# One core's inference step: loads, splits and turns of five stages put in another order

### Which function is being tuned?

```
def hybrid_layer(x, p, ...):
    xn = rms_norm(x, norm_mix)
    h, gate_b_in, gate_c_in, u, gate_a, gate_s = jnp.split(xn @ w_in, SPLITS, axis=-1)
    conv_y, new_conv_buf = causal_dwconv(gate_c_in * h, conv_buf, conv_a_w, conv_a_b)
    z_a = (gate_b_in * conv_y) @ w_out_a
    ssm_y, new_re, new_im = s5_mimo(u, s_re, s_im, ...)
    ssm_y = jax.nn.gelu(ssm_y)
    z_b = (ssm_y @ w_glu_a) * jax.nn.sigmoid(ssm_y @ w_glu_b)
    x = x + (jax.nn.sigmoid(gate_a) * z_a + jax.nn.sigmoid(gate_s) * z_b) @ w_o
    up_a, up_b = jnp.split(rms_norm(x, norm_ffn) @ w_up, 2, axis=-1)
    up_a, new_ffn_buf = causal_dwconv(up_a, ffn_buf, ffn_conv_w, ffn_conv_b)
    x = x + (jax.nn.gelu(up_a) * up_b) @ w_down
    x = x + jax.nn.sigmoid(rms_norm(x, norm_ple) @ w_ple_gate) * (p @ w_ple)
    return x, ...                
```

### Which lines change?

1. The start. TensorE turns the identity, into a PSUM bank that nothing reads (keep_busy): 14 times ahead of x's first part, 7 times behind it, 12 times ahead of the first chunk. The load of the second weight tile goes behind loads of small tensors and behind a wait for x's third part. The turn of the roots, which stood behind chunk (0, 2), goes into it ahead of its sixth weight tile; the sample's turn stays behind.
2. The SSM. scan_samples goes behind the conv of the third tile on VectorE. On SP the first two loads for the next stage go ahead of states_turn(0), the other two ahead by a state. The outputs run in the order YO: (0,0), (0,1), (1,0), (1,1), (0,2), (0,3), (1,2), (1,3), then q = 2 and 3. ScalarE's split of a weight tile comes ahead of the first evictions.
3. The output product. ScalarE's hi and GpSimd's lo run for tile n + 2 instead of n + 1, ahead of the square of n. p's turns come behind products 2, 4, 6 (before: 2, 3, 4), and PLW is made in two halves. The first half's roots are spread one product earlier.
4. The up product's start. For f = 0 VectorE makes second and third ahead of the weight sums of f = 1, b_late behind them. ScalarE makes first_quarter ahead of up_hi(1, 1), and GpSimd's first sums wait until f = 0 is done.
5. From up to down. SP's t_store goes a pair earlier, to the odd f of the same pair. The first w_loads, g_load and g_store are put in another order, and the semaphores of the first weight pairs change; on VectorE three low parts of the down product change place with evictions.

The core of the diff:

```diff
-            load(1, tiles_of(win, IN_U + 1))
...
+            sp.wait_ge(s_x[2], 16)
+            load(1, tiles_of(win, IN_U + 1))
...
+            gate_load(0, 0, 0)
+            out_load(0, 0, 0)
             states_turn(0)
-            gate_load(0, 0, 0)
+            gate_load(1, 0, 1)
             states_turn(1)
-            out_load(0, 0, 0)
...
-            for f in range(FT):
+            for f in range(FT - 1):
                 if f:
                     g_store(f - 1)
                 if f + 2 < FT:
                     up_load(f + 2)
-                if f >= 3 and f % 2:
-                    t_store((f - 3) // 2)
-                if f % 2 == 0:
+                if f % 2:
+                    t_store(f // 2)
+                else:
                     t_load(f // 2)
...
             w_load(0)
             w_load(1)
             t_store(KD - 1)
+            sp.wait_ge(s_gs, 16 * (FT - 5))
+            sp.wait_ge(s_up, 7 * (FT - 1) + 1)
+            g_load(GA16[:, 0:12:2, :], KD, 6, 0, s_ga[0])
             w_load(2)
             w_load(3)
-            sp.wait_ge(s_gs, 16 * (FT - 1))
...
+            g_store(FT - 2)
             sp.wait_ge(s_up, 7 * (FT - 1) + 2)
-            g_load(GA16[:, 1:9:2, :], KD + 6, 4, 0, s_ga[0])
             g_load(GA16[:, 11:16:2, :], 0, 3, 0, s_gb)
             g_load(GA16[:, 12:15:2, :], 3, 2, 0, s_gb)
+            sp.wait_ge(s_gs, 16 * (FT - 1))
+            g_load(GA16[:, 1:9:2, :], KD + 6, 4, 0, s_ga[0])
...
+            lo(G_P5 + 1, 1)
             for n in range(NO):
-                if n + 1 < NO:
-                    lo(G_P5 + n + 1, (n + 1) % 2)
+                if n + 2 < NO:
+                    lo(G_P5 + n + 2, n % 2)
                 if n % DT < DT - 1:
                     add_squares(n)
...
-            pool.wait_ge(s_xcd, 7 * KH)
+            pool.wait_ge(s_up, 7)
...
+                    hi(g + 2, 0, i * 4 + (n + 1), DT, i, 4)
                     if first:
                         evict_y(0)
-                    hi(g + 2, 0, i * 4 + (n + 1), DT, i, 4)
-                    if first:
                         evict_y(1)
...
+            hi(G_P5 + 1, 1, N_P5)
             for n in range(NO):
-                if n + 1 < NO:
-                    hi(G_P5 + n + 1, (n + 1) % 2, N_P5 + n)
+                if n + 2 < NO:
+                    hi(G_P5 + n + 2, n % 2, N_P5 + n + 1)
...
-            scan_samples()
             conv_b(2)
             va_lo(2)
+            scan_samples()
...
-                if f + 1 < FT:
+                if 0 < f < FT - 1:
                     for t in range(4):
                         w_sum(f + 1, t)
                 second(f)
                 third(f)
+                if f == 0:
+                    for t in range(4):
+                        w_sum(1, t)
+                    b_late(0)
...
+            def keep_busy(count):
+                for _ in range(count):
+                    tr(PS[:, 3, 0:P], IDN[:, :], IDN[:, :])
 
             pe.wait_ge(s_idn, 5)
+            keep_busy(14)
             for t in range(3):
                 x_turn(t)
+                if t == 0:
+                    keep_busy(7)
...
+            keep_busy(12)
             u_chunk(0, 0, True)
...
-            u_chunk(0, 2, True)
-            rs_turns()
+            u_chunk(0, 2, True, lambda k: rs_turns() if k == 5 else None)
+            rs_sample_turn()
```

More of the change, by code:

```diff
@@ L104 @@
 M_PT = M_YO(CT)
+YO = ((0, 0), (0, 1), (1, 0), (1, 1), (0, 2), (0, 3), (1, 2), (1, 3), *((q, s) for q in (2, 3) for s in range(4)))
 M_OUT = M_PT + 5
@@ L476, in w_raw_count @@
             q = s // 2
-            return (32 * (FT // 2) if q % 4 < 2 else 0) + 32 * (q // 4) + (16 if s == ND - 1 else 32)
+            return (32 * (FT // 2) if q % 4 >= 2 else 0) + 32 * (q // 4) + (16 if s == ND - 1 else 32)
         def dn_raw(s):
@@ L1103, in evict_states, with evict_y @@
                     evict_misc(k, S[:, 4 * q + j, :, NB:SW], bank(k)[:, 0:2 * UC].rearrange("p (c n) -> p c n", n=UC))
-            def evict_y(q):
-                for s in range(4):
-                    k = M_YO(q) + s
+            def evict_y(half):
+                for r in range(4 * half, 4 * half + 4):
+                    q, s = YO[r]
+                    k = M_YO(0) + r
                     if q == 0:
@@ L1241, in _ @@
                     copy(PHW[:, :], DST[:, :, :].rearrange("p f n -> p (f n)")).then_inc(s_pwh, 1)
-                for k in {3: (0, 1), 4: (2, 3), 5: (4,)}.get(n, ()):
+                for k in {3: (0, 1), 5: (2, 3), 7: (4,)}.get(n, ()):
                     p_hi(k)
@@ L1548, in rs_evict @@
                 dve.wait_ge(s_md, M_RS[b] + 1)
-                last = nc.vector.tensor_copy(RS[:, 512 * b:512 * b + 512], bank(M_RS[b])[:, :])
-                if b == 1:
+                if b == 0:
+                    for r in range(2):
+                        last = nc.vector.tensor_copy(RS[:, 512 * r:512 * r + 512], bank(M_RS[r])[:, :])
+                else:
                     last = nc.vector.tensor_copy(RS[:, SEQ:T], PS[:, 2, 512 - NB:512])
@@ L1914, in _ @@
                 tt(x_half(XT, m, h), pair(wo_bank(n)), xr(n), ALU.add).then_inc(s_ev, 1)
-                for k in {3: (0, 1), 4: (2, 3), 5: (4,)}.get(n, ()):
+                for k in {3: (0, 1), 5: (2, 3), 7: (4,)}.get(n, ()):
                     p_lo(k)
-                if n == 5:
+                if n in (4, 6):
                     dve.wait_ge(s_pwh, 1)
-                    tt(PLW[:, :], DST[:, :, :].rearrange("p f n -> p (f n)"), PHW[:, :].bitcast(F32), ALU.subtract).then_inc(s_pwl, 1)
+                    f = n // 2 - 2
+                    w = slice(f * D, (f + 1) * D)
+                    tt(PLW[:, w], DST[:, f, :], PHW[:, w].bitcast(F32), ALU.subtract).then_inc(s_pwl, 1)
                 if n == DT - 1:
@@ L2299, in x_turn, with u_chunk @@
                     last.then_inc(s_xt, 1)
-            def u_chunk(n, c, first):
+            def u_chunk(n, c, first, between=lambda k: None):
                 w = UCOL[c + 1] - UCOL[c]
@@ L2305, in u_chunk @@
                 for k in range(DT):
+                    between(k)
                     if first:
@@ L2437, in inputs_to_states, with outputs @@
                     last.then_inc(s_md, 1)
-            def outputs(q):
-                if q == 0:
+            def outputs(half):
+                if half == 0:
                     pe.wait_ge(s_to, 32 * CH)
                     pe.wait_ge(s_wc, 64)
-                pe.wait_ge(s_ul[q], 160 * (1 + q // 2))
-                pe.wait_ge(s_sc[q], 64)
-                for s in range(4):
-                    b = misc(M_YO(q) + s)
+                for r in range(4 * half, 4 * half + 4):
+                    q, s = YO[r]
+                    pe.wait_ge(s_ul[q], 160 * (1 + q // 2))
+                    pe.wait_ge(s_sc[q], 64)
+                    b = misc(M_YO(0) + r)
                     for idx in range(2):
@@ L2550, in _ @@
                     pe.wait_ge(s_p, 48)
-                for k in {2: (0, 1), 3: (2, 3), 4: (4,)}.get(n, ()):
+                for k in {2: (0, 1), 4: (2, 3), 6: (4,)}.get(n, ()):
                     transpose_p(k)
```

34 lines of the change are left out of this document (16 added, 18 removed).

### Where does the old version spend its time?

The page is one execution under the profiler, slowest core; times in us unless marked ns, Lnnn a source line. Parts: engine busy times, 40 slices in busy tenths (PEclk is TensorE's granted clock), DMA queues, the critical chain, the costliest instruction groups (busy, mean ns, idle before and its releaser), DMA issues.

```text
span 1519.3 us, 26659 instructions
## 1 busy us (share of the span) xinstructions
PE 1470.4 (97%) x11022; PEld 1452.6 (96%) x11022; DVE 925.6 (61%) x1263; ACT 562.8 (37%) x816; POOL 263.1 (17%) x149
## 2 busy tenths in 40 slices
PE   7999999999999999899999999999997999999998
PEld 7899999999999999789999999999997999999998
DVE  4997697233322222276877777777774697568355
ACT  6212311333322322253533334333333443336344
POOL 1222221112212213552111111101011000001120
PEclk9999999999999999999999999999999999999999
DMA  6715436522211116444423444444436953322312
GB/s 190 219 53 129 75 68 161 156 72 76 76 40 55 47 37 188 146 139 154 126 90 129 131 139 140 140 139 140 140 112 239 346 182 97 98 77 96 101 39 112
DMA packets 204556, 185.90 MB, mean 122 GB/s; under 512 B 22144, under 2 KB 169260, under 8 KB 202974
## 3 DMA queue, kind: packets, MB, share of 16 engines
q1 hardware_dynamic: 197794, 175.81, 38.4%
q10 hardware_dynamic: 6656, 8.57, 1.6%
HBM read 134.15 MB, written 49.12 MB: 121 GB/s over the span
## 4 chain that ended last, share of the span: by engine, by line
PE 65%; issue 23%; DVE 4%; POOL 4%; ACT 2%; DMA 1%; SPq 0%; POOLq 0%; ACTq 0%; DVEq 0%
PE PS L2614 27%; PE PS L2640 14%; PE PS L2239 6%; PE PS L2543 4%; PE PS L2684 4%; POOL WL L910 3%; PE PS L2325 2%; PE PS L2574 2%; PE PS L2310 1%; PE PS L2666 1%; PE PS L2434 1%; PE PS L2745 1%; PE PS L2298 1%; DMA XN<-in_x_prompt 0%; PE PS L2424 0%
## 5 line engine op out<-in xcount | busy, mean ns | idle before, releaser
L2614 PE MATMUL PS<-XC,WR 128*128 128x256 f32 x3696 | 440.1, 281 | 3.4 <-DVE TC L1988 2.0
L2614 PEld LDWEIGHTS PS<-XC,WR 128*128 128x128 f32 x3696 | 439.4, 188 | 4.1 <-issue 1.8
L910 POOL TENSOR_TENSOR WL<-WST,WH 128x1024 fp32r<-128x1024 f32 x72 | 173.7, 2414 | 758.1 <-ACT WH L981 758.1
L2640 PE MATMUL PS<-AR,WR 128*128 128x256 f32 (+1 forms) x1848 | 221.8, 283 | 8.2 <-issue 8.2
L2640 PEld LDWEIGHTS PS<-AR,WR 128*128 128x128 f32 x1848 | 221.7, 190 | 8.3 <-issue 8.3
L981 ACT ACTIVATE WH<-WST 128x1024 fp32r<-128x1024 f32 x72 | 72.5, 1008 | 258.6 <-PE PS L2239 165.0
L2239 PE MATMUL PS<-XH,WH 128*128 128x344 f32 x672 | 143.9, 322 | 1.9 <-POOL WL L910 1.3
L2239 PE MATMUL PS<-XL,WH 128*128 128x344 f32 x672 | 142.5, 320 | 0.0
L2239 PE MATMUL PS<-XH,WL 128*128 128x344 f32 x672 | 141.9, 319 | 0.0
L964 POOL TENSOR_TENSOR TP<-TP 128x512 f32<-128x512 f32 x44 | 63.1, 1434 | 385.9 <-DMA TP<-in_w_down 381.2
L2239 PEld LDWEIGHTS PS<-XH,WH 128*128 128x128 f32 x672 | 112.3, 188 | 2.8 <-POOL WL L910 1.6
(11 more groups left out here) (360 smaller groups left out, 2371.5 us busy)
## 6 DMA issues: line engine op xcount, KB each, us to landing
WU<-in_w_up SPq DMA_DIRECT2D x44, 512.0 KB, 5.7
WST<-in_w_in SPq DMA_DIRECT2D x32, 512.0 KB, 4.5
gscr<-TC SPq DMA_DIRECT2D x22, 516.0 KB, 3.3
TP<-in_w_down SPq DMA_DIRECT2D x22, 512.0 KB, 6.2
tscr<-TP SPq DMA_DIRECT2D x11, 1024.0 KB, 8.0
RW<-tscr SPq DMA_DIRECT2D x44, 256.0 KB, 3.3
RW<-in_w_down SPq DMA_DIRECT2D x33, 256.0 KB, 5.7
WST<-in_w_o SPq DMA_DIRECT2D x16, 512.0 KB, 3.7
```

The lines of the kernel that those rows point to most:

```text
L910: nc.gpsimd.tensor_tensor(WL[:, w], WST[:, slot, 0:tiles * P], WH[:, w].bitcast(F32), ALU.subtract).then_inc(s_wl, 1)
L2614: last = mm(pair_cols(b, c), WR[:, idx, lo, w], xc(idx, xl, k)[:, HCOLS[c]], start=(first and k == 0 and r == 0), stop=(k == KH - 1 and r ...
L2640: last = mm(pair_cols(DN_BANK[p], c), WR[:, s % NW, lo, p * P:(p + 1) * P], AR[s % NA][:, xl, HCOLS[c]], start=(i in DN_FRESH and k == 0 a ...
```

### How fast was the old version?

| | us |
|---|---|
| median of three executions (lowest, highest) | 1522.26 (1521.99, 1522.85) |
| profiled execution | 1521.1 |
| its span, first to last instruction | 1519.3 |
| TensorE busy | 1470.4 (97%) |
| VectorE, ScalarE, GpSimd busy | 925.6, 562.8, 263.1 |
| mean granted clock of TensorE, as a share of 2.4 GHz | 0.992 |

### What happened to the run time?

Change in run time: -1.6%.

The changed kernel takes 1497.82 us (median of four executions, 1495.93 to 1500.25) beside 1522.55 for the kernel before in the same session: ratio 0.9838, 95% interval 0.9821 to 0.9855. The forecast was 1494, the range 1486 to 1508. The profiled execution took 1495.93 (span 1494.1), 25.2 us less than the profiled one of before, where the sum had 28.1.

A forecast was written before the change was run, and what follows sets the result against it. TensorE, busy 97% of the span, was taken to bound the kernel. Gains 2.5 + 0.8 + 13.3 + 1.7 + 9.8 = 28.1 us from 1521.1 gave 1493.0, on the median's scale 1494, range 1486 to 1508.

The forecast's parts named there:

- The chain was the one told: Start: roots' turn inside the chunk lets VectorE pass GpSimd's split; wait +1.7, half clock +1.5, cost 0.3, total +2.9.
- 0.4 was to be lost: Start: identity turns and the later second weight tile load together taken as -0.4 us, bounds -0.8 to +2.7.
- The brake: Start: ScalarE's late weight tile copy makes TensorE wait up to 2.7 us at x's next turn, perhaps dropping its clock.
- the wait at the first eviction: SSM outputs: first bank free at 260.3 because a ScalarE split goes first, TensorE wants it about 259.1; cost 1.2 us.
- Case B: Output product: GpSimd's split meets VectorE's work, half the gain, about 6.5 us, goes; 1501 us, chance 0.16.
- A split of 4.42 us against 3.9: Output product: a split reaching 4.42 us must end within 3.9; two such were to cost 0.6 each, 1.2 given back.
- the two-input one that the prediction named: VectorE operations with two SBUF inputs were said to exclude GpSimd ones reading SBUF for the whole instruction.
- which "stays" in the forecast: Output product: the slow first product was expected to remain, with no gain counted.
- the two waits: Up product's start: TensorE idles at 739.42 and one product later; VectorE's sums moved behind evictions win 1.7 us.
- the landing of the store of f = 20: Border: the store leaves near 1154 and lands in some 5.5 us, so the last four gate tiles issue near 1159.8.
- 2.1 of the 2.6 that the half clock cost: Border: half-clock time saved in the down product, besides 7.7 us of waiting, for +9.8 in all.
- The rate told, 391 GB/s: Border: transfers run at 0.391 MB per us; 5.5 MB left from 1148.8 take 14.2 us, to 1163.0.

The follow-up runs named there:

- The return to the old order: The changed kernel with the roots' turn behind the first product's third chunk again; ratio 0.9846 to the kernel before.
- by the experiment: The changed kernel with ScalarE's first four output evictions ahead of the weight split again, the new output order kept; ratio 0.9806 to the kernel before.
- the experiment shows: The changed kernel with the gate store of f = 20 and the four last gate tiles ahead of the second four weight tiles; ratio 0.9800 to the kernel before.
- The repeat: The changed kernel once more, unaltered; ratio 0.9818 to the kernel before, span 1496.0 us.
- gate_tiles_first: The changed kernel with the gate store of f = 20 and four last gate tiles requested ahead of other gate and weight tiles; ratio 0.9800 to the kernel before.

### Why was the prediction right, and where it was not?

The time lay in the range and the sign was certain; the sum was 2.9 us too high, and that is the balance of larger errors.

1. **Start, forecast -2.5, measured -4.4.** The chain was the one told: small operation free of the split, eviction early, product started by the split, no half clock. The return to the old order put its price at 3.1, told as 2.9. The other 1.3 us come ahead of it, where 0.4 was to be lost: the quicker first products let x's turns end 1.3 earlier. The brake was there (ScalarE waits 1.58 us for the tile, TensorE 1.80), but it took less than the 2.7 gained. The load's new place doesn't contribute (0.2 the other way). How much the turns of the identity bring is open, as told above: 0.35 us in the one execution without them, whose clock was better than before's, and a fall of the clock behind the new wait, which the prediction had feared, in four others.
2. **SSM outputs, forecast -0.8, measured +0.9.** The size belongs to this execution: the same code took 500.5 to 502.8 us in the other traces without half clock in this stage, beside 502.2 here and 501.3 before. The step that failed is the wait at the first eviction, 1.2 us told and 2.14 measured. Its split was priced right (1.0 told, 0.94 by the experiment); without it 0.2 was to be left (259.3 against 259.1), and 1.20 is left, since TensorE came 5.9 us earlier than before (258.6 to 252.7) and VectorE's conv sum, which holds ScalarE, only 3.4 (257.87 to 254.44). And the reload of u, 1.74 us, was not in the sum at all: the new order holds SP for two more outputs. Another wait, of 1.12 us for ScalarE's copies at 118, was missed too.
3. **Output product, forecast -13.3, measured 13.9 in the stretch told** (98.8 to 84.9). The split of the edits holds: each takes away its waits. Case B, that GpSimd would meet VectorE there, did not come: the longest split of the stage is 2.96 us. (A split of 4.42 us against 3.9 is 0.5 by the prediction's own terms, not 0.6.) Yet the pair at the start is real: beside GpSimd's split VectorE's small operation takes 2.36 us, and 0.28 in the changed kernel, where it meets none. The Trainium skill, "SBUF — State Buffer", "Who interferes with whom", has GpSimd and a VectorE operation in a two-port mode exclude each other for a whole instruction, and names this one-input form among those that can enter it (not the two-input one that the prediction named); these two times agree. The rest of the stage's 16.6 is above all a half-clock stretch of 3.0 us at the first products, which "stays" in the forecast. That it was missing in this profile is luck: nine of the twelve traces have it, at 1.5 to 3.0 us.
4. **Up product, forecast -1.7, measured -3.7**: the two waits are gone, and a wait of 1.49 us in the last f, that the sum had left out: there VectorE's eviction stood behind splits whose weight tiles had come late, and these tiles are asked for some 20 us earlier now. That is read from the traces and was not tried by itself. Before, on ScalarE and TensorE:

```profile
1160.68 1.15 ACT L981 ACTIVATE WR<-RW 128x512 fp32r<-128x512 f32 x2 [9.61 <-DMA RW<-in_w_down]
...
1164.44 3.08 PE L2614 MATMUL PS<-XC,WR 128*128 128x256 f32 x24 [1.49 <-DVE TC L1988]
```

   One f earlier a wait of 0.53 us for VectorE is 1.50 to 1.61 in four of the other runs.
5. **Border, forecast -9.8, measured -4.5 and no half clock saved.** Here the step that failed is the landing of the store of f = 20, put at 5.5 us without a row for it: it took 8.6 (1130.64 to 1139.2). With it fell "2.1 of the 2.6 that the half clock cost", since the wait was not short: 3.7 us keep the half clock. The start itself was told as 1168, with 1166.5 to 1169.5 around it; moved by the 22.0 us by which the last f began earlier, 1147.48 is 1169.5, the late end, and the last f ended 1.7 us sooner than reckoned (4), so TensorE waited that much more. The rate told, 391 GB/s, ran only at the end (388 from 1139.2 to 1146.0; 342 from 1130.6 to 1139.2, at a DMA share of 1.02). The four tiles had to wait for a store, which shared the engines with four weight tiles and six gate tiles asked for ahead of it and five gate tiles behind it; the experiment shows that the order of these requests is worth 3.7 us and, with it, the clock. The Trainium skill, "TensorE: Matmul & The Clock Gate", Part 1, has the clock low by default and released by activity; the trace agrees, with 5.12 us of products at 0.50 behind the wait.
6. **Tail, forecast 0, measured +2.4**: half clock of 3.4 us in untouched code. The forecast counted clock losses only behind waits that it knew. The repeat has this fall too, three other traces have half of it, and one has none, on the same code: its chance should have stood in the range.

The sum thus came near by luck as well: 1.9 more at the start, 0.6 in the output product's stretch, 2.7 around it and 2.0 in the up product (7.2) stood against 1.7 at the outputs, 5.4 at the border with the down product and 3.0 in the tail and behind it (10.1).

### What carries over to other kernels?

Read the order of requests, not only bytes: a transfer that waits for a store is placed ahead of everything that nobody awaits yet. When operations are moved ahead, look what is late next on each queue, as with u, whose reload was tied to a count that the new order made later. And where every product is in a row, judge edits by stage times and waits in the trace, with half-clock stretches taken out, before the total; and look at the same stage in several executions, since a wait for a transfer can differ by more than the edit (u: 0.61 to 2.29 us).

### What was not expected of the hardware?

The fall of TensorE's clock is not fixed by the code: the same kernel ran once with falls at 1146 and 1470 us and once at 257, 588, 1148 and 1472. A fall cost 1.4 to 3.4 us in these traces. It follows waits of 1.2 to 8.2 us, but also 18 or 20 products of one column: in the last gate with 0.97 us of waiting ahead of them, and in gate_tiles_first three times, at 637.7, 685.5 and 1381.8, without a listed wait of TensorE ahead of them. And a load of 512 KB asked for 5 us earlier was there only 0.24 us earlier while the transfer engines were full.
